# Expert rows moved by indexed transfers between device-memory tables, the last expert peeled off, weights stored by tiles

### What is the reference?

```python
def moe_swiglu(h, w_router, w_gate, w_up, w_down):
    t = h.reshape(B * S, Dm)
    probs = jax.nn.softmax((t @ w_router).astype(jnp.float32), axis=-1)
    top_p, top_i = lax.top_k(probs, TOP_K)
    top_p = top_p / jnp.sum(top_p, axis=-1, keepdims=True)
    combine = jnp.sum(jax.nn.one_hot(top_i, N_EXPERTS) * top_p[..., None], axis=1)
    out = jnp.zeros_like(t)
    for e in range(N_EXPERTS):          # w_gate[e], w_up[e]: 1024 x 3584, w_down[e]: 3584 x 1024
        out = out + combine[:, e:e + 1] * swiglu(t, w_gate[e], w_up[e], w_down[e])
    return out.reshape(B, S, Dm)
...
h = h + moe_swiglu(rms_norm(h, ffn_norm[1]), ...)
return rms_norm(h, final_norm)
```

### What was edited?

Tokens and the residual are stored to two tables in device memory. For each item but the last a small matmul sums three facts per slot (token, weight, whether it is taken), GpSimd gathers the next item's rows by an indirect DMA, TensorE transposes them, the weight is multiplied in with the activation, and GpSimd adds the output rows to the table `sums` by an indirect DMA with add. The last item is written out behind the loop and keeps a scatter by matmul, now of two fp32r halves; `h` is read back from `sums` before it. The loads of an item after the last are gone. All weights are reordered on the host so that the 8 KB of a partition lie in one piece. The diff, cut:

```diff
-ITEMS = NEXP + EXTRA + 1
+ITEMS = NEXP + EXTRA
...
+        tokens = nc.dram_tensor("tokens", (S, D), F32, kind="Internal").ap()
+        sums = nc.dram_tensor("sums", (S + P, D), F32, kind="Internal").ap()
...
                 for j in js:
                     kind, c, half = MOE_LOADS[j]
-                    if kind == "down":
-                        src = moe_d[e, :, 4 * c + 2 * half:4 * c + 2 * half + 2, :]
-                    else:
-                        src = (moe_g if kind == "gate" else moe_u)[e, :, 4 * half:4 * half + 4, 512 * c:512 * c + 512]
-                    load(first + j, src, **loop)
+                    w = {"gate": moe_g, "up": moe_u, "down": moe_d}[kind]
+                    load(first + j, w, e * (2 * CHUNKS) + (2 * c + half), **loop)
...
+            sp.wait_ge(h_ready[3], 2 * TT)
+            for tt in range(TT):
+                sp.dma_start(sums[tt * P:(tt + 1) * P, :], h[:, tt, :]).then_inc(h_stored, 16)
+            for tt in range(TT):
+                sp.wait_ge(hn_ready[3], 2 * tt + 2)
+                sp.dma_start(tokens[tt * P:(tt + 1) * P, :], hn[:, tt, :]).then_inc(tokens_stored, 16)
...
-            load_moe(0, (2,), nxt + PER_ITEM, t=more + (NEXP - 2), per=PER_ITEM)
...
+            def sum_facts():
+                for tt in range(TT):
+                    last = mm(bank(7)[0:CAP, 0:FACTS], gatherP[:, tt, :], facts[:, tt, :], start=(tt == 0), stop=(tt == TT - 1))
+                last.then_inc(facts_summed, 1)
...
                     last.then_inc(weights_used, 1)
-                    if j == 2:
+                    if final and j == 8:
+                        pe.wait_ge(weight_known, i + 1)
                         for tt in range(TT):
-                            last = nc.tensor.transpose(bank(7)[0:CAP, tt * P:(tt + 1) * P], scatterP[:, tt, :], ident)
+                            last = nc.tensor.transpose(bank(7)[0:CAP, P + tt * P:P + (tt + 1) * P], gatherP[:, tt, :], ident)
                         last.then_inc(sT_transposed, 1)
                     if kind == "gate" and half == 0 and c > 0:
                         turn_act(c - 1)
+                    if not final and j == 14:
+                        pe.wait_ge(built, i + 2)
+                        pe.wait_ge(row_known, i + 2)
+                        sum_facts()
                     if j == PER_ITEM - 3:
                         turn_act(CHUNKS - 1)
-                        pe.wait_ge(built, i + 2)
-                        gather()
-
-                pe.wait_ge(sT_ready, i + 1)
-                pe.wait_ge(xe_ready, i * 2 + 4)
-                for d in range(2):
-                    for tt in range(TT):
-                        if tt == 0:
-                            pe.wait_ge((yt_act, yt_dve)[d], i + 1)
-                        mm(bank(4 + 2 * tt + d), scatterT[0:CAP, tt * P:(tt + 1) * P],
-                           ytok[0:CAP, d * 512:(d + 1) * 512], start=True, stop=True).then_inc(scattered, 1)
+                        if not final:
+                            pe.wait_ge(rows_landed, i * 16 + 16)
+                            for k in range(KT):
+                                last = nc.tensor.transpose(token_block(k), rows_in[0:CAP, k * P:(k + 1) * P], ident[0:CAP, 0:CAP])
+                                if k % 4 == 3:
+                                    last.then_inc(gathered, 1)
+
+            with pe.Fori(0, most) as i:
+                expert(i, False)
+            expert(most, True)
+            pe.wait_ge(sT_ready, 1)
+            for d in range(2):
+                scatter(d)
...
-                        v.tensor_tensor(act_e[0:CAP, :], silu_e[0:CAP, :], bank(1)[0:CAP, :], ALU.mult).then_inc(act_done, 1)
+                        v.scalar_tensor_tensor(out=act_e[0:CAP, :], in0=silu_e[0:CAP, :], scalar=slot_weight[0:CAP, :],
+                                               in1=bank(1)[0:CAP, :], op0=ALU.mult, op1=ALU.mult).then_inc(act_done, 1)
...
+            with pool.Fori(0, most) as i:
+                pool.wait_ge(token_known, i + 1)
+                pool.wait_ge(tokens_stored, 16 * TT)
+                pool.wait_ge(gathered, i * 2 + 2)
+                pool.sem_inc(rows_asked, 1)
+                nc.gpsimd.indirect_dma_start(rows_in[0:CAP, :], None, tokens[:, :], on_rows(slot_token)).then_inc(rows_landed, 16)
+                pool.wait_ge(row_known, i + 2)
+                pool.wait_ge(y_copied, i * 2 + 2)
+                pool.wait_ge(h_stored, 16 * TT)
+                pool.wait_ge(y_added, i * 16 + 16)
+                pool.sem_inc(sum_asked, 1)
+                nc.gpsimd.indirect_dma_start(sums[:, :], on_rows(slot_row), y_rows[0:CAP, :], None,
+                                             compute_op=ALU.add).then_inc(y_added, 16)
...
+    for name in _COLUMNS:
+        arrays[name] = tiles(np.asarray(inputs[name]).reshape(KT, P, -1, 256), 2, 1, 0, 3)
+    for name in _ROWS:
+        arrays[name] = tiles(np.asarray(inputs[name]).reshape(-1, 2, P, D), 0, 2, 1, 3)
+    for name in _EXPERTS:
+        arrays[name] = tiles(np.asarray(inputs[name]).reshape(NEXP, 2, 4, P, CHUNKS, 512), 0, 4, 1, 3, 2, 5)
```

More of the change, by code:

```diff
@@ L55 @@
 ABSENT = -1000.0
+FACTS = 3
 LNEXP_SET = 6
@@ L108 @@
 for _name, _n in (("ident", P), ("eps", 1), ("one", 1), ("ustrict", P), ("ones", P), ("hgmask", P), ("places", CAP),
-                  ("experts", NEXP), ("over_k", EXTRA * BLOCKS * NEXP), ("over_e", BLOCKS * NEXP),
+                  ("experts", NEXP), ("token", TT), ("spare", 1), ("over_k", EXTRA * BLOCKS * NEXP), ("over_e", BLOCKS * NEXP),
                   ("over_base", BLOCKS * NEXP), ("reset", 2 * S), ("cos", S), ("sin", S),
@@ L140, in constants @@
     put("experts", np.arange(NEXP)[None])
+    put("token", r[:, None] + P * np.arange(TT)[None])
+    put("spare", S + r[:, None])
     nj = BLOCKS * NEXP
@@ L317, in trunk_kernel @@
         gatherP = take(TT, CAP)
-        scatterP = take(TT, CAP)
-        scatterT = take(S)
+        facts = take(TT, FACTS)
+        slot_weight = take(1)
+        slot_token = take(1).bitcast(U32)
+        slot_row = take(1).bitcast(U32)
+        slot_rowf = take(2)
+        rows_in = take(D)
+        y_rows = take(D)
         silu_e = take(512)
         act_e = take(512)
-        ytok = take(D)
         take = carve(frarena)
@@ L325, in trunk_kernel @@
         actT = take(2, 4, P)
+        take = carve(hT[:, :, :, :].rearrange("p a b c -> p (a b c)"))
+        scatterT = take(S)
+        ysplit = take(2, D)
         slot_filled = [sem(f"slot_filled{s}") for s in range(RAWS + MORE_RAWS)]
@@ L375, in trunk_kernel @@
             "silu_done", "act_done", "act_turned", "actT_hi", "actT_ready"))
-        y_half, yt_act, yt_dve = sem("y_half"), sem("yt_act"), sem("yt_dve")
+        y_half, y_hi, y_split = sem("y_half"), sem("y_hi"), sem("y_split")
+        facts_summed, token_known, row_known, weight_known = (
+            sem("facts_summed"), sem("token_known"), sem("row_known"), sem("weight_known"))
+        tokens_stored, rows_landed = sem("tokens_stored"), sem("rows_landed")
+        y_copied, y_added, rows_cleared = sem("y_copied"), sem("y_added"), sem("rows_cleared")
+        rows_asked, sum_asked = sem("rows_asked"), sem("sum_asked")
+        h_stored, h_back = sem("h_stored"), sem("h_back")
         scattered, added = sem("scattered"), [sem(f"added{tt}") for tt in range(TT)]
         normed = sem("normed")
[L381 to L391, removed]
+        w_in, w_kv, w_q = t["hgrn_w_in"], t["w_kv"], t["dil_w_q"]
+        hg_out, at_out = t["hgrn_w_out"], t["dil_w_out"]
+        ff_g, ff_u, ff_d = t["ffn_w_gate"], t["ffn_w_up"], t["ffn_w_down"]
+        moe_g, moe_u, moe_d = t["moe_w_gate"], t["moe_w_up"], t["moe_w_down"]
         consts, params, gains = t["consts"], t["params"], t["gains"]
         x_tok = t["x"][0].rearrange("(t p) d -> p t d", p=P)
+        tokens = nc.dram_tensor("tokens", (S, D), F32, kind="Internal").ap()
+        sums = nc.dram_tensor("sums", (S + P, D), F32, kind="Internal").ap()
         out_tok = out[0].rearrange("(t p) d -> p t d", p=P)
@@ L404, in _, with load @@
         def _(sp):
-            def load(n, src, t=0, per=0):
+            def load(n, w, tile, t=0, per=0):
                 back = distance(RAW_OF, n, per)
@@ L409, in load @@
                     sp.wait_ge(split_ready, t * per + (n - back + 1))
-                k = src.shape[1]
-                sp.dma_start(raw_of(n).rearrange("p (k n) -> p k n", k=k), src).then_inc(slot_filled[RAW_OF[n]], 16)
+                sp.dma_start(raw_of(n), w[bass.ds(tile * P, P), :]).then_inc(slot_filled[RAW_OF[n]], 16)
             def load_hg(p, first, order=(1, 0, 2, 3), **loop):
@@ L416, in load_hg @@
                     c = (1, 0, 2, 3)[j]
-                    load(first + j, w_in[:, :, bass.ds(p * 256 + c * D, 256)], **loop)
+                    load(first + j, w_in, p + c * GROUPS, **loop)
             def load_out(first, w):
                 for j in range(4):
-                    load(first + j, w[:, 2 * j:2 * j + 2, :])
```

(179 more changed lines are left out.)

### What does the profiler show before the change?

How to read it: one execution, slowest core, us unless ns; L and a number is a source line. 1 busy time by engine, 2 the same in 40 slices (tenths; PEclk the granted TensorE clock), 3 DMA queues, 4 the chain that set the end, 5 groups by cost and what they waited for, 6 DMA issues and landing times.

```text
span 1754.9 us, 25254 instructions
## 1 busy us (share of the span) xinstructions
PE 1680.3 (96%) x9586; PEld 1441.7 (82%) x9586; DVE 1347.7 (77%) x1210; ACT 1004.1 (57%) x810; POOL 82.2 (5%) x29
## 2 busy tenths in 40 slices
PE   6997999989999999799999999999999999999997
PEld 6986999978888987688788788788788788787886
DVE  5775555577768595588888888888888888888887
ACT  4563433433333433377677677677677677676776
POOL 0000000013213040000000000000000000000000
PEclk9998999999999999799999999999999999999999
DMA  8452555645334252599999999999999999999993
GB/s 276 137 187 73 187 196 192 203 129 184 112 104 137 78 188 74 195 342 372 328 348 377 330 346 372 328 354 371 329 349 374 327 347 374 327 353 358 344 350 143
DMA packets 234356, 460.34 MB, mean 262 GB/s; under 512 B 7120, under 2 KB 83152, under 8 KB 234192
## 3 DMA queue, kind: packets, MB, share of 16 engines
q1 hardware_dynamic: 234320, 459.85, 73.9%
HBM read 458.77 MB, written 1.05 MB: 262 GB/s over the span
## 4 chain that ended last, share of the span: by engine, by line
PE 59%; issue 34%; POOL 4%; DVE 1%; ACT 1%; DVEq 0%; POOLq 0%; ACTq 0%
PE ps L530 18%; PE ps L532 18%; PE ps L531 18%; POOL arena L1466 4%; PE ps L783 2%; PE ps L797 1%; PE ps L844 1%; ACT split L872 1%; PE ps L706 0%; PE ps L766 0%; PE ps L732 0%; DVE arena L1442 0%; PE ps L720 0%; DVE split L1084 0%; DVE arena L1262 0%
## 5 line engine op out<-in xcount | busy, mean ns | idle before, releaser
L1084 DVE TENSOR_TENSOR split<-raw,split 128x2048 fp32r<-128x2048 f32 x376 | 868.7, 2314 | 215.5 <-ACT split L872 211.4
L872 ACT CAST split<-raw 128x2048 fp32r<-128x2048 f32 x376 | 718.3, 1911 | 370.2 <-PE ps L532 368.8
L530 PE MATMUL ps<-split,frarena 128*128 128x512 f32 (+1 forms) x1624 | 624.3, 384 | 5.1 <-DVE arena L1262 3.8
L532 PE MATMUL ps<-split,frarena 128*128 128x512 f32 (+1 forms) x1624 | 615.9, 379 | 0.0
L531 PE MATMUL ps<-split,frarena 128*128 128x512 f32 (+1 forms) x1624 | 612.8, 377 | 0.0
L530 PEld LDWEIGHTS ps<-split,frarena 128*128 128x128 f32 x1624 | 305.2, 188 | 64.1 <-issue 8.5
L532 PEld LDWEIGHTS ps<-split,frarena 128*128 128x128 f32 x1624 | 305.1, 188 | 59.4
L531 PEld LDWEIGHTS ps<-split,frarena 128*128 128x128 f32 x1624 | 305.2, 188 | 58.9 <-issue 1.7
L530 PE MATMUL ps<-hT,split 128*128 128x256 f32 x672 | 189.8, 282 | 15.2 <-DVE arena L1262 8.4
L531 PE MATMUL ps<-hT,split 128*128 128x256 f32 x672 | 187.5, 279 | 0.0
L532 PE MATMUL ps<-hT,split 128*128 128x256 f32 x672 | 187.3, 279 | 0.0
(11 more groups left out here) (186 smaller groups left out, 1396.3 us busy)
## 6 DMA issues: line engine op xcount, KB each, us to landing
raw<-in_moe_w_gate SPq DMA_DIRECT2D x98, 1024.0 KB, 5.1
raw<-in_moe_w_up SPq DMA_DIRECT2D x97, 1024.0 KB, 5.5
raw<-in_moe_w_down SPq DMA_DIRECT2D x88, 1024.0 KB, 5.1
raw<-in_w_kv SPq DMA_DIRECT2D x24, 1024.0 KB, 7.5
raw<-in_hgrn_w_in SPq DMA_DIRECT2D x16, 1024.0 KB, 6.7
cst<-in_moe_w_up SPq DMA_DIRECT2D x16, 1024.0 KB, 6.1
cst<-in_moe_w_down SPq DMA_DIRECT2D x16, 1024.0 KB, 5.0
raw<-in_dil_w_q SPq DMA_DIRECT2D x12, 1024.0 KB, 6.4
```

The source lines that it names most:

```text
L530: mm(out, stationary(0), moving(0), start=start, stop=False, **more)
L532: return mm(out, stationary(1), moving(0), start=False, stop=stop, **more)
L872: nc.scalar.copy(split[:, SPLIT_OF[n], 0, :], raw_of(n)).then_inc(hi_ready, 1)
L1084: v.tensor_tensor(split[:, s, 1, :], raw_of(n), split[:, s, 0, :].bitcast(F32), ALU.subtract).then_inc(split_ready, 1)
```

### How long did it take before?

| | |
|---|---|
| median of 3 runs | 1756.96 us |
| the profiled execution's own time | 1756.73 us |
| its span | 1754.9 us |
| TensorE busy | 1680.3 us (96%) |
| VectorE busy | 1347.7 us (77%) |
| ScalarE busy | 1004.1 us (57%) |
| DMA | 460.34 MB, mean 262 GB/s; 83152 of 234356 packets under 2 KB |
| granted TensorE clock, mean | 0.986 |

### What did the forecast say?

TensorE, busy 119.59 of 120 us, was taken to set the expert stage's time. Savings of 7 x 4.2 = 29, 8 x 1.7 = 14 and about 2.5 us sum to 45: 1757 - 45 = 1712; predicted 1713 us, between 1700 and 1734.

### Faster or slower?

Run time went down by 2.4%.

| | before | after |
|---|---|---|
| median | 1756.22 us (4 runs, 1754.20 to 1760.42) | 1714.79 us (4 runs, 1709.61 to 1717.66) |
| ratio, 95% interval | | 0.9759 (0.9739 to 0.9778) |
| profiled execution, its span | 1756.73, 1754.9 us | 1717.66, 1715.8 us |
| TensorE / VectorE / ScalarE busy | 1680.3 / 1347.7 / 1004.1 us | 1635.6 / 1322.3 / 1001.7 us |
| DMA packets, MB | 234356, 460.34 | 66235, 466.34 |

The change makes the kernel 41.4 us faster by the medians.

What follows compares the result with a forecast made beforehand.

Steps and rivals of the forecast that it cites:

- The scatter, 4.2 us per item: Expert stage, TensorE: removing the scatter matmuls saves 4.2 us in each of seven items; the eighth keeps a cheaper one.
- The gather, 1.7 us per item and not 2.9: Expert stage: eight transposes replace gather matmuls, saving 2.9 us, but a 1.1 us wait for activations leaves 1.7 per item.
- The row transfers: Expert stage: the indirect DMA transfers of token rows have tens of us of slack.
- The weights' rate: Expert stage, DMA: the doubt; 386 GB/s wanted, some 396 with rows; expected to hold, perhaps with a few us of waits.
- a slower end of 1786 us: Expert stage: DMA engines already at their limit, 366 GB/s, 123.6 us per item, 1786 us in all; chance of slower 0.04.
- the length of an item: Expert stage: an item takes about 120 us before the change and 114 us after.
- The sum, 45 us: Whole kernel: 29 us from scatters, 14 from gathers, about 2.5 at the end; 1757 - 45 = 1712.
- The opening of the stage: Start of the expert stage: the prediction's sum has no term for it.
- the facts product: Expert stage, TensorE: the small product for the slot facts costs what the two weight transposes did.
- The end: End of the kernel: about 2.5 us gained, mainly because an unused load's split ahead of the last normalisation is gone.
- the split of a load nobody uses: Directly ahead of the last normalisation: 2.28 us of VectorE, its removal the main part of about 2.5 us gained.

### Why was the prediction right?

**The time and its cause.** Forecast were 1713 us, between 1700 and 1734, because TensorE's queue sets the time of the expert stage, where one item of work is one expert with its tokens. Measured were 1714.79 us, against 1756.22 before. The main cause is TensorE time removed from every expert's item: an item shrank from 126.05 to 120.37 us. Leaving the scatter matmuls and adds out of the old kernel took 4.26 us from each item (1726.08 us in all); putting the matmul gather back into the changed kernel added 1.56 us to each (1724.88 us in all).

**The scatter, 4.2 us per item.** The forecast read it from the start of its first matmul to the end of its last. Measured were 4.26 us, so this term was right.

**The gather, 1.7 us per item and not 2.9.** The forecast was that the matmuls' time would not come back in full, because VectorE had always finished the last activations only 1.8 us after the gather's start. In the trace the gather's 3.52 us, counted to the next weights, gave way to 0.82 us of transposes and a wait of 1.14 us for those activations. The gain was 1.56 us. The mechanism was right, read off one VectorE row; the size was 0.14 us too large.

**The row transfers.** They were said to have tens of us of slack. The first gathered rows were asked for at 790.98 us, landed after at most 5.8 us and were wanted at 853.19; no wait of TensorE in the stage is put down to them.

**The weights' rate.** It was treated as the one serious doubt, with a slower end of 1786 us if the DMA engines were at their limit at a share of 0.97, and the new layout was the reason to expect that the rate would hold. The share was no limit and the layout was not needed: with the old layout put back into the changed kernel the stage ran at 374 GB/s with a share of 1.02, an item took 120.38 us, and the kernel 1711.99 us. With the tile layout alone the old kernel took 1757.35 us, ratio 0.9997. The Trainium skill, "DMA: Bandwidth & Descriptors", Bandwidth, says of transfers between device memory and on-chip memory that "the HBM side (~358) binds". The 374 GB/s over 240 us on this one core go past that figure, so for a core that streams by itself the measurement decides. The same section's table has 425 GB/s for 16 MB transfers with the other core of the pair idle, and its note gives about 358 GB/s to each core when both stream; the 374 GB/s lie below the 425, and no run here tests either figure further.

**A step that was wrong: the length of an item.** The prediction put it at "about 120 us" before and 114 after, from which it worked out a need of 386 GB/s, 396 with the row traffic. The distance between two scatters is 126.05 us before, and between two indirect adds 120.37 after. So the weights needed 44.04 MB / 120.37 us = 366 GB/s, and the rows another 7 (1.57 MB in two items). The stretches that the prediction quoted were 120 us long because they had been asked for at that length. The error made the doubt look larger than it was: even at the supposed limit of 366 GB/s, 45.2 MB take 123.6 us, which is less than the 126.05 us of before. A limit there could have eaten part of the gain, but not led to 1786 us. The error did not enter the sum.

**The sum, 45 us.** The profiled pair differs by 39.1, the medians by 41.4. These terms were sized wrong, in the pair:

- The opening of the stage, forecast at nothing, cost 2.4 us. Of these 0.6 came from before it; 1.8 came from the facts product and from a first gather that took 7.08 instead of 5.85 us.
- Six items gained 5.68 instead of 5.9 us each, and the first item 1.5 instead of 1.7 us, together 1.5 us less.
- The last item's matmuls behind its 1.8 us wait ran slower, which cost about 1.7 us.
- The end gained 1.9 instead of 2.5 us, and not mainly by the split of a load nobody uses. That split took 2.28 us of VectorE, but ScalarE's last factor for the normalisation was ready only at 1749.64, when the split had already ended, so most of it ran beside ScalarE's work. Behind the last add 0.7 us were gained; the other 1.2 us lie ahead of it, where the last item's scatter is. No run took the two apart.

The prediction said that the facts product costs what two transposes did. In the loop the facts product and the indirect add together cost 0.14 us more than those transposes, so that holds. At the opening it does not: there the granted clock is 0.50, no transposes made room, and the gather behind the facts product took longer. The opening took 7.15 to 7.20 us in the three kernels with the old opening and 8.69 to 8.97 us in the three with the facts product.

### What carries over to other kernels?

When one engine is busy 99.7% of a loop, count what its queue would lose per pass, and then look what the removed work was covering: here 1.14 of 2.7 us came back as a wait. A DMA share near 1.0 was not a limit here, and no engine waited for a load; look at the waits first. Take the length of a loop's pass between two equal events, never from the window that one chose.

### What did the runs show of the hardware?

- A DMA share of 0.97 left room: over the same stretch of 240 us the rate rose from 353 to 374 GB/s with the same pieces of 2 and 4 KB, and the share to 1.02, with no wait on loads. Pieces of 8 KB lowered the share from 0.97 to 0.92 at 353 and 355 GB/s, and the time not at all.
- An indirect gather of 96 rows of 4 KB took GpSimd 0.93 us and landed 5.7 us after its issue; an indirect add of as much took GpSimd 1.44 us and 10.9 us to land. Both are medians of two, beside a load stream of 371 GB/s with the rows in it, and both were hidden.
- An idle time of 1.80 us of TensorE at the end of the last item was followed in one of three traces by matmuls every 0.43 instead of 0.23 us for some 3.5 us, at a granted clock of 0.55, close to the lower level of 1.2 GHz; in the other two (old layout; gather put back) the same idle time changed nothing. Seven idle times of 1.14 us changed nothing in either kernel that had them. What decides it was not tried.
- The granted clock was at 0.50 when the opening products began, in the kernel before and in the changed one. The mean of the gather's second part was 0.72 in the one and 0.52 in the other, and the 32 gather matmuls took 5.75 to 5.97 us in the three kernels without the facts product and 6.79 to 7.08 us in the three with it. Why the clock rises later there was not tried and stays open.
